# The order of VectorE's copy of a head's output and its mask of the next scores, in the attention steps of a hybrid decoder

### What does this kernel compute?

```python
z = h @ w_in_even[i]
xa, gc, gb, q, k, v = jnp.split(z, SPLITS, axis=-1)
ya, cbuf = short_conv(xa, gc, gb, conv_st[i], conv_w[i])
...
s = jnp.einsum('bnqkgd,bnskd->bnkgqs', qp, kb, preferred_element_type=jnp.float32) * (HEAD_DIM ** -0.5)
s = jnp.where(valid[None, :, None, None], s, NEG)
m = jnp.maximum(jnp.max(s, axis=-1, keepdims=True), sk)
p = jnp.exp(s - m)
denom = jnp.sum(p, axis=-1, keepdims=True) + jnp.exp(sk - m)
p = (p / denom).astype(dtype)
o = jnp.einsum('bnkgqs,bnskd->bnqkgd', p, vb)
...
x = x + jnp.concatenate([ya, yb], axis=-1) @ w_out_even[i]
```

### What does the change do?

In a step in which TensorE multiplies head `h` by the values and also turns head `h + 1`, VectorE's copy of the output of `h` now stands ahead of the mask and maximum of the head that starts in that step; before, it stood behind them. These are the heads 0, 2, 4, 6, 8, 11, 13, 15 and 17, in the steps 6, 9, 12, 15, 18, 23, 26, 29 and 32, and in each of them a head starts. The other copies keep their place, and the work is the same.

```diff
+            def turned_at_once(h, s):
+
+                return START[h] + PV_LAG == s and h + 1 < HALVES and START[h + 1] + T_LAG == s
+
             for s in range(SLOTS):
+                for h in range(HALVES):
+                    if turned_at_once(h, s):
+                        copy_attn(h)
                 for h in range(HALVES):
                     if START[h] == s:
                         mask_and_max(h)
                 for h in range(HALVES):
-                    if START[h] + PV_LAG == s:
+                    if START[h] + PV_LAG == s and not turned_at_once(h, s):
                         copy_attn(h)
                 for h in range(HALVES):
                     if START[h] + T_LAG - 1 == s:
```

### Where does the old version spend its time?

The page is one execution under the profiler, slowest core; times in us unless marked ns, Lnnn a source line. Parts: engine busy times, 40 slices in busy tenths (PEclk is TensorE's granted clock), DMA queues, the critical chain, the costliest instruction groups (busy, mean ns, idle before and its releaser), DMA issues.

```text
span 1810.0 us, 33419 instructions
## 1 busy us (share of the span) xinstructions
PE 1786.8 (99%) x13885; PEld 1747.1 (97%) x13885; DVE 1248.8 (69%) x1852; ACT 717.2 (40%) x1215; POOL 98.6 (5%) x127
## 2 busy tenths in 40 slices
PE   7999999999999999999999999999999999999999
PEld 6998888999999999999999999999999999999999
DVE  6357775467766666878686784766666687868674
ACT  6333333145433333524243347743333352424331
POOL 1200000140000000000000122200000000000000
PEclk9999999999999999999999999999999999999999
DMA  6310111322344334754435212234443474444422
GB/s 212 103 47 24 36 36 54 99 84 90 135 154 151 133 138 170 259 181 169 152 134 187 78 58 76 72 139 147 149 152 141 155 275 156 166 144 165 166 96 97
DMA packets 138679, 234.44 MB, mean 130 GB/s; under 512 B 6832, under 2 KB 85088, under 8 KB 134784
## 3 DMA queue, kind: packets, MB, share of 16 engines
q1 hardware_dynamic: 135040, 222.99, 35.6%
q0 software_dynamic: 3200, 9.21, 1.8%
q10 hardware_dynamic: 288, 0.09, 0.0%
HBM read 161.07 MB, written 71.47 MB: 128 GB/s over the span
## 4 chain that ended last, share of the span: by engine, by line
PE 94%; DVE 2%; ACT 1%; issue 1%; POOL 0%; ACTq 0%; DVEq 0%; POOLq 0%
PE out L873 20%; PE out L875 19%; PE out L874 19%; PE scores L875 5%; PE scores L874 5%; PE scores L873 5%; PE turned L875 5%; PE turned L874 5%; PE turned L873 5%; PE turned L1056 1%; PE scores L1004 1%; PE turned L1038 1%; PE out L1332 1%; ACT b_hi L1750 1%; PE turned L944 0%
## 5 line engine op out<-in xcount | busy, mean ns | idle before, releaser
L873 PE MATMUL out<-b_hi,ring 128*128 128x268 f32 (+1 forms) x2048 | 584.4, 285 | 2.0 <-DVE ring L2456 1.3
L875 PE MATMUL out<-b_hi,ring 128*128 128x268 f32 (+1 forms) x2048 | 585.1, 286 | 0.0
L874 PE MATMUL out<-b_lo,ring 128*128 128x268 f32 (+1 forms) x2048 | 584.5, 285 | 0.0
L1586 ACT ACTIVATE ring<-wide 128x512 fp32r<-128x512 f32 x360 | 218.8, 626 | 535.2 <-DVE wide L2278 216.4
L873 PEld LDWEIGHTS out<-b_hi,ring 128*128 128x128 f32 x2048 | 385.8, 188 | 2.7 <-DVE ring L2456 1.5
L874 PEld LDWEIGHTS out<-b_lo,ring 128*128 128x128 f32 x2048 | 385.2, 188 | 0.1
L875 PEld LDWEIGHTS out<-b_hi,ring 128*128 128x128 f32 x2048 | 385.3, 188 | 0.0
L2289 DVE TENSOR_TENSOR ring<-wide,ring 128x512 fp32r<-128x512 f32 x360 | 244.8, 688 | 130.0 <-ACT ring L1586 129.1
L873 PE MATMUL out<-act_hi,w_hi 128*128 128x352 f32 (+2 forms) x656 | 219.7, 335 | 9.1 <-DVE act_lo L2004 7.7
L874 PE MATMUL scores<-b_lo,ring 128*128 128x268 f32 (+1 forms) x784 | 223.8, 285 | 0.0
L874 PE MATMUL turned<-b_lo,ring 128*128 128x268 f32 (+1 forms) x784 | 223.8, 285 | 0.0
(11 more groups left out here) (221 smaller groups left out, 2600.6 us busy)
## 6 DMA issues: line engine op xcount, KB each, us to landing
wide<-in_w_up SPq DMA_DIRECT2D x32, 1024.0 KB, 5.8
wide<-in_w_down SPq DMA_DIRECT2D x32, 1024.0 KB, 5.1
b_full<-h_dram SPq DMA_DIRECT2D x28, 1072.0 KB, 5.1
b_full<-h_dram SPq DMA_DIRECT2D x28, 1056.0 KB, 5.3
h_dram<-hid SPq DMA_DIRECT2D x64, 268.0 KB, 2.1
h_dram<-hid SPq DMA_DIRECT2D x64, 264.0 KB, 2.3
h_dram<-hid SPq DMA_DIRECT2D x16, 804.0 KB, 3.7
h_dram<-hid SPq DMA_DIRECT2D x16, 792.0 KB, 3.8
```

The costliest lines, as they stand in the source:

```text
L873: nc.tensor.matmul(out, lhs[0], rhs[0], start=first, stop=False, skip_group_check=skip)
L874: nc.tensor.matmul(out, lhs[0], rhs[1], start=False, stop=False, skip_group_check=skip)
L875: return nc.tensor.matmul(out, lhs[1], rhs[0], start=False, stop=last, skip_group_check=skip)
L1586: nc.scalar.activation(cells(ring, n, 0), left_source(U, q), ACT.Copy).then_inc(left_hi, 1)
```

### How fast was the old version?

| | |
|---|---|
| time, median of 3 runs | 1814.98 us (1811.63 to 1815.04) |
| time of the profiled execution | 1811.82 us |
| span of the profiled execution | 1810.0 us |
| TensorE busy, matmul | 1786.8 us (99%) |
| VectorE busy | 1248.8 us (69%) |
| ScalarE busy | 717.2 us (40%) |
| TensorE's share of the chain that ended last | 94% |
| stretch from 110 to 318 us, which holds the attention steps | TensorE 205.01 of 208.00 us busy, VectorE 145.39, ScalarE 74.94 |
| granted clock in that stretch | 1.00 |

### What did the forecast say?

TensorE was taken to set the pace where the change acts. Losses of 1.6 + 0.2 + 0.9 + 0.2 = 2.9 us, with no lasting gain, led to 1817.7 us, 0.15% slower, in a range of 1813.0 to 1820.5.

### What happened to the run time?

The kernel needs nearly the same time, 0.13% more.

The kernel with the change took 1815.60 us (median, 1813.94 to 1819.13) where the kernel before took 1813.88 us in the same series (1811.53 to 1815.35), 22 executions each. The two medians differ by 1.7 us. The ratio worked out from all these executions is 1.0013, with a 95% interval of 1.0007 to 1.0019, which is worth 2.4 us (the averages, 1816.08 and 1813.79 us, differ by 2.3 us): the change made the kernel slower by about 2 us. The profiled execution took 1815.41 us, with a span of 1813.6 us against 1810.0 before; busy times are nearly the same (TensorE 1787.9 us against 1786.8, VectorE 1248.7 against 1248.8, ScalarE 716.4 against 717.2).

A forecast was written before the change was run, and what follows sets the result against it.

The forecast's parts named there:

- The wait of 2.46 us at the turn of step 18: TensorE in step 18, waiting for VectorE's output copy: the 2.46 us goes but is not kept, the next wait takes it.
- Steps 9, 12, 15 and 23 would each get a new wait of 0.4 us: Later mask, exponentials and probability copies delay the next value product: 0.4 us in each step, 1.6 us together.
- Step 18 would lose 1.1 us: Value product after step 18 moves from 208.3 to 208.5, 0.2 us; step 15's later ScalarE work adds 0.9 us.
- Step 26 would lose 0.2 us: Attention step 26, one of the nine changed steps: a loss of 0.2 us.
- The sum, 2.9 us: All attention-step losses: 1.6 + 0.2 + 0.9 + 0.2 = 2.9 us, with no gain that would stay.
- The strongest way to the other side: Attention steps: later exponentials stay hidden, only the 2.8 us of waits goes, time 1812.2 us; chance of faster 0.08.

### Why was the prediction right?

The main cause of the measured loss of 0.13% (ratio 1.0013, interval 1.0007 to 1.0019) is ScalarE's program order. In nine of the 36 attention steps the change makes VectorE copy a head's output first and mask the next scores second. The mask therefore has to wait for the value product of the step (TensorE's product of probabilities and values) and starts later, by 3.3 us in step 12 (164.62 against 161.27). Behind the mask stand the maximum (2.8 us with the mask) and then ScalarE's 2.1 us of exponentials, and ScalarE has its copies of the turned probabilities, those that TensorE has just transposed in its "turn" of a head, behind these exponentials. The next value product reads these copies. TensorE waited 4.6 us for them, where it had not waited before, and gained back 2.4 us of the 2.8 us that it had waited at the turns for VectorE's copy. That this order is the cause was shown by altering it: with ScalarE's copies ahead of the exponentials beside the change, the kernel took 1812.27 us where the kernel before took 1813.51 (ratio 0.9991, interval 0.9982 to 1.0000), and those waits were gone, though the mask stayed late. ScalarE's new order is no gain by itself: without the change it took 1817.26 us (ratio 1.0024), because it delays a weight split and with it VectorE, and the wait at the turn of step 18 grew to 4.39 us.

Point by point:

- *The wait of 2.46 us at the turn of step 18 would go, but the next wait would take what it gave.* Right. It fell to 0.36 us, and the value product behind it waited 2.83 us instead. With the change in this step alone the turn started 2.69 us earlier, the next value product 0.05 us later than in the trace of before, and the time was unchanged (ratio 1.0001, interval 0.9992 to 1.0010).
- *Steps 9, 12, 15 and 23 would each get a new wait of 0.4 us, 1.6 us together.* Right: from the value product of each of these steps to that of the next, TensorE fell back by 0.27, 0.42, 0.39 and 0.44 us, 1.5 us together.
- *Step 18 would lose 1.1 us: 0.2 us by its own order and 0.9 us because the late ScalarE work of step 15 delays a weight split and with it VectorE.* The way was right, and its size a little too large: 0.80 us measured. In one execution with the change in all its steps but step 15 it was 0.12 us, so step 15's share is 0.68 us.
- *Step 26 would lose 0.2 us.* It lost 0.12 us.
- *The sum, 2.9 us.* These terms came to 1.52 + 0.80 + 0.12 = 2.44 us in the trace, and the ratio is worth 2.4 us. The forecast of 1817.7 us (the base and 2.9 us make 1817.9) was 2.1 us above the measured median of 1815.60; 1.1 us of that is the base, since the kernel before had a median of 1814.98 us in three executions and 1813.88 us in 22. The medians of the two kernels differ by only 1.7 us, so the loss in the time is known to some tenths of a microsecond at best, and the single terms rest on one trace of each kernel.
- *The strongest way to the other side, that the later exponentials stay hidden.* They did not: in step 12 of the kernel before ScalarE stood idle 2.03 us between its exponentials and the turn, and its copies ended 0.73 us ahead of the value product (169.46 against 170.19), 2.8 us to spare in all, and the mask moved by 3.3 us. With what was over, TensorE waited.

The prediction did not have TensorE's clock. In the profiled execution it fell to half behind the 2.83 us wait of step 18 and took another 1.40 us, which is why the two spans differ by 3.6 us and not by 2.4. It does not look like the cause of the measured loss: the four executions of the changed kernel whose mean granted clock was 1.000 took 1814.30 us on average, and the eight such executions of the kernel before in another series took 1811.95 us, 2.35 us less.

VectorE and ScalarE taking their lists strictly in order is what the whole account rests on. The Trainium skill, "TensorE: Matmul & The Clock Gate", section "Architectural detail: the array is 16× 32×32, not 1× 128×128", paragraph on engine queue depths, says the same of these two engines (strict first in, first out, while TensorE may pull weight loads ahead). The trace agrees: in step 18 the turned probabilities lay ready from about 205.1 to 208.87 us, while ScalarE stood idle until 206.79 at an exponential that was not ready.

### What carries over to other kernels?

Moving a job ahead in the list of an engine that works in order puts another one back, and pays only as far as whatever waits for that other job has time to spare: here the mask moved by 3.3 us, and 2.8 us were to spare. Before swapping two jobs, follow what hangs on the one that is put back, through the lists of all the engines, to the next instruction of the engine that sets the pace. When one engine's order is changed, the order of the engine fed by it may have to follow: here VectorE's new order lost 0.13%, ScalarE's alone 0.24%, and the two together won 0.09%, with an interval that just reaches no gain. A wait that vanishes from one row of the waits should be looked for in the next row before it is counted as won.

### What did the runs show of the hardware?

TensorE's clock fell to its lower level behind pauses of 2.09, 2.10, 2.69 (in two kernels), 2.83 and 4.39 us between its products, and stayed at the higher one behind others of 2.09, 2.10 and 2.46 us. The wait of 2.69 us in step 18, with the change in that step alone, left this (stretch, length, busy time and instructions of TensorE, its weight loads, VectorE, ScalarE and GpSimd, then the granted clock, the DMA share and GB/s):

```profile
207.00:209.00 2.00, 0.65 (x4) 0.47 (x6) 0.00 (x0) 1.29 (x5) 0.00 (x0) 0.74 0.00 0
209.00:211.00 2.00, 2.00 (x10) 1.06 (x7) 0.51 (x3) 0.00 (x0) 0.00 (x0) 0.50 0.00 0
```

A pause of 2.1 us far behind attention, ahead of the same instruction in all these kernels, left the clock at 1.00 in the profiled executions of before (2.10 us) and with the change (2.09 us). It was followed by a fall where ScalarE's copies were put ahead of its exponentials, with the change beside it (2.09 us) and without it (2.10 us). The two timeline rows of that pause, first of before and then with both orders changed:

```profile
1149.59 0.60 PE L931 MATMUL turned<-rs,const 128*128 128x215 f32 x2 [2.10 <-issue]
```

```profile
1148.86 0.97 PE L931 MATMUL turned<-rs,const 128*128 128x215 f32 x2 [2.09 <-issue]
```

There the granted clock was 1.00 from 1148 to 1152 us before, and 0.62 with both orders changed; the span with both orders changed is 0.9 us longer than the span of before although its attention ended 0.7 us earlier, so the fall took about 1.6 us. Two such places, of 1.4 and 1.6 us, would account for much of the spread of one kernel's times. That is not shown place by place; only the mean clock of each execution supports it: executions of the kernel before took 1811.95 us on average at a mean clock of 1.000, 1813.65 at 0.999 and 1815.09 at 0.998. The Trainium skill, "TensorE: Matmul & The Clock Gate", section "What's actually happening", gives two levels for this clock gate, 1.2 and 2.4 GHz, and calls the lower one the default, which activity lifts. The rows agree with 0.50 and 1.00 on either side of each fall; the shares between them, 0.65 and 0.74, are stretches in which the level changed.
